# Expert layer on eight cores: sum of squares of h in another bank, scaled rows of wave 0 on GpSimd, the first routing split, a small first gather, the second output projection between earlier tiles

## The chip, the cores and the metric

One Trainium2 chip, all 8 cores. Each core works on its own 64 of the 512 tokens and computes the shared keys and values for itself; there is no traffic between cores. The metric is device microseconds of the slowest core.

## The reference

One decoder layer, float32, 512 tokens of width 1024:

```
a = rms_norm(x, ln1_g); proj = a @ w_in
o_n = nsa_attention(...)   # 8 heads: compressed, selected and windowed branch, gated
o_s = swa_attention(...)   # 8 heads, window 128, with sinks
h = x + concat(o_n, o_s) @ w_out
g = rms_norm(h, ln2_g)
q = (g @ peer_wq) -> 8 heads x 2 halves x 128
s = q . keys                      # 128 scores for each head and half
s1, i1 = top_k(s[..., 0, :], 16);  s2, i2 = top_k(s[..., 1, :], 16)
cs, ci = top_k(s1 + s2 over 16 x 16 pairs, 16);  e = i1 * 128 + i2
gate = softmax(cs)
out = sum over 8 heads x 16 experts of gate * gelu(g . u[e]) * v[e]
return rms_norm(h + out, lnf_g)
```

With 512 tokens all selected blocks are taken, so the selected branch is full causal attention. What weighs is the last part: each token reads 128 rows of u and 128 of v, 4 KB each.

## The kernel before, in words

**Tokens and waves.** A core's 64 tokens are two waves of 32 (WT). In the attention a wave's 32 tokens and 4 heads fill the 128 partitions. There are 12 attention steps (6 for each wave), numbered over waves, kinds (window, selected, windowed NSA) and head groups; `shift(n)`, `exponentials(n)`, `scale(n)`, `turn(n)`, `keep_turned(n)` and `weigh(s)` (two steps at once) are the stages of a step on VectorE, ScalarE, VectorE, TensorE, ScalarE and TensorE. `keep_out` moves the weighed values, `project_out(wave, b)` multiplies them by w_out in 8 blocks of 4 matmuls, `add_residual` makes h (h2 in the code).

**Peer part.** `turn_h`, `peer_queries`, `peer_scores` make the scores; one call of `peer_queries(wave, i)` (64 matmuls, L592) serves 4 heads of 32 tokens. `route(i)` on VectorE takes the top 16 of 16 x 16 in two halves of eight: the very best index first (L1125, semaphore best_found), the first eight (decode at L1095, semaphore routed), then the second eight. So the four routings give 4 x 16 columns of indices: TILES = 64 tiles. For one tile GpSimd issues one indirect DMA (L939), which puts one expert's u and v row (8 KB together) into each of the 128 partitions. `dot(n)` on VectorE (L1162) is u times the token's h, `tile(n)` on ScalarE the gelu (L833) and the spreading of the weight (L838), `weights(n)` on VectorE the gate's product (L1174), and `mix(n)` on TensorE (L637) adds weight times v into PSUM.

**h for the dots.** `scale_h(wave)` (L1258) multiplies h by the gain, one product for each quarter of the partitions, into a zeroed tile; `send_h` (L624) sums it over the partitions by a matmul, so that every partition holds its token's whole row, and `spread_h` copies it back. `square_h`, `sum_h` (L616), `finish_h` (L1002) and `root` (L890, on GpSimd) give the norm of h, which comes in only as a scale of the gelu and of the gates. `sum_h(0)` writes bank 3 and `peer_scores(0, 0)` writes the same bank, so the scores wait for `h_mean`.

**Slots.** Tiles land in 9 slots: five in v_rows, four in wo, the memory of w_out. Until the second output projection is done (semaphore out_made at 2) the four in wo are closed, so the first FEW = 8 tiles use slots 4 to 7 twice over. `free_slot(n)` makes the gather of tile n wait for the mixing of the tile that was in its slot, for out_made in tiles 8 to 11.

**Order.** Everything is ordered by hand: each engine has its own list, and semaphores join them. In the loops over tiles the lines `if n == ...` put other work between two tiles: on TensorE the rest of the attention of wave 1 after tiles 0 and 1, the second output projection after tiles 2 to 4, the queries and scores of wave 1 at 5 to 12; on VectorE the residual at 5, route(1) at 8, route(2) at 15, route(3) at 27. GpSimd's own list ahead of the gathers is two memsets of h_reps, `distances(1, g)` and `root`. SP issues the loads of weights; its list is not changed.

## Time and profile before

| | us |
|---|---|
| median of 3 runs (lowest, highest) | 318.73 (318.54, 318.95) |
| the profiled execution, whole | 316.72 |
| its span, core 4 (the slowest) | 314.9 |
| spans of cores 0 to 7 | 314.5, 314.4, 310.9, 313.2, 314.9, 312.5, 313.3, 310.9 |
| busy in core 4: TensorE, VectorE, ScalarE, GpSimd | 184.3, 179.4, 104.4, 104.2 |
| moved by DMA in core 4 | 97.52 MB, of which 67.11 MB on the software queue |

An execution is longer than its span by what lies around the first and the last instruction. The page of the profile cuts the span of the slowest core into 40 slices of 7.9 us; windows give the same for stretches that are asked for, with the busy time of each engine, the granted clock, the DMA engines' busy share and the GB/s. In a timeline a row is the start, the time taken, the engine, the line, the operation and its operands; in brackets stands how long the engine had been idle and what ended that.

### The profile page before, as it was taken

Reading aid. Unit: us, or ns where it says so; the run is one execution under the profiler, and the core shown is the slowest. Engines: PE = TensorE matmul, PEld = TensorE weight load, DVE = VectorE, ACT = ScalarE, POOL = GpSimd, SP = SyncE. Lnnn points to the kernel's source line nnn. Section 1 sums busy time; section 2 is a strip of 40 time slices with the busy share of each in tenths; the row PEclk is TensorE's granted clock in tenths of the full one; section 3 lists DMA queues with packets and bytes.
Section 4 is the critical chain, followed back from the end, with each engine's and each line's share of the span. In section 5 each row is a group of like instructions: output and inputs, shape, how many; then the busy total and the mean of one; then the engine's idle time right before and its main releaser. Section 6 shows DMA issues by size and latency. Waiting matters only on the chain.

```text
span 314.9 us, 4296 instructions; the slowest of 8 cores (310.9 to 314.9 us)
## 1 busy us (share of the span) xinstructions
PE 184.3 (59%) x1524; PEld 94.9 (30%) x1524; DVE 179.4 (57%) x524; ACT 104.4 (33%) x259; POOL 104.2 (33%) x93
## 2 busy tenths in 40 slices
PE   7799999999977673923950564056333324232250
PEld 6588897446444441411410110001000000000010
DVE  1756470076299755588379778957453534535530
ACT  3758073167322731111360331063212152211210
POOL 0101313424015135721350686075555323353000
PEclk9599999999999999585785555555555555555555
DMA  6999999999996989999999999999999999999950
GB/s 172 307 335 343 339 331 324 344 304 339 325 323 205 287 275 306 334 343 335 341 336 349 313 288 334 339 348 332 339 347 338 337 341 340 285 330 336 303 221 17
DMA packets 15285, 97.52 MB, mean 310 GB/s; under 512 B 1696, under 2 KB 2208, under 8 KB 6432
## 3 DMA queue, kind: packets, MB, share of 16 engines
q0 software_dynamic: 9792, 67.11, 64.0%
q1 hardware_dynamic: 5472, 30.14, 29.3%
q8 instruction: 12, 0.20, 0.3%
q14 instruction: 9, 0.07, 0.1%
HBM read 96.98 MB, written 0.26 MB: 309 GB/s over the span
## 4 chain that ended last, share of the span: by engine, by line
PE 34%; DMA 29%; DVE 16%; issue 11%; ACT 6%; POOL 2%; SPq 1%; POOLq 0%; DVEq 0%; ACTq 0%
DMA wo<-in_uv,expert 24%; PE ps L592 4%; DVE wo L1162 4%; DVE v_rows L1162 3%; PE ps L637 3%; DMA v_rows<-in_uv,expert 3%; PE ps L367 3%; PE ps L375 3%; PE ps L376 3%; PE ps L482 2%; DMA r<-in_xT 2%; ACT act_out L833 2%; PE ps L489 2%; PE ps L400 2%; PE ps L624 2%
## 5 line engine op out<-in xcount | busy, mean ns | idle before, releaser
L637 PE MATMUL ps<-v_rows,rstd_b 128*32 128x256 f32 x304 | 36.5, 567 | 62.9 <-ACT rstd_b L838 52.9
L939 POOL DMA_INDIRECT v_rows<-in_uv,expert x36 | 44.1, 1226 | 57.4 <-PE ps L637 44.2
L1162 DVE CUSTOM_DVE_ANT_0 v_rows<-v_rows,r 128x1024 f32<-128x1024 f32 x38 | 46.5, 1224 | 23.0 <-DMA v_rows<-in_uv,expert 22.5
L637 PE MATMUL ps<-wo,rstd_b 128*32 128x256 f32 x208 | 27.2, 614 | 50.1 <-ACT rstd_b L838 49.8
L833 ACT ACTIVATE act_out<-act_in,stat 128x1 f32<-128x1 f32 x64 | 18.9, 295 | 112.6 <-DVE act_in L1162 112.6
L939 POOL DMA_INDIRECT wo<-in_uv,expert x24 | 30.1, 1256 | 41.9 <-PE ps L637 34.8
L1162 DVE CUSTOM_DVE_ANT_0 wo<-wo,r 128x1024 f32<-128x1024 f32 x26 | 31.9, 1225 | 16.1 <-DMA wo<-in_uv,expert 15.2
L637 PEld LDWEIGHTS ps<-v_rows,rstd_b 128*32 128x32 f32 x304 | 7.7, 131 | 89.1 <-ACT rstd_b L838 84.6
L1174 DVE SCALAR_TENSOR_TENSOR wgt<-act_out,rgsum,gate 128x1 f32<-128x1 f32 x64 | 14.0, 220 | 32.1 <-ACT act_out L833 31.6
L838 ACT ACTIVATE rstd_b<-own,wgt 128x32 f32<-128x32 f32 x64 | 20.6, 321 | 20.4 <-DVE wgt L1174 19.0
L637 PEld LDWEIGHTS ps<-wo,rstd_b 128*32 128x32 f32 x208 | 5.2, 138 | 71.7 <-ACT rstd_b L838 68.2
L592 PE MATMUL ps<-r 128*32 128x256 f32 x256 | 17.5, 426 | 0.8 <-issue 0.8
L890 POOL TENSOR_TENSOR stat<-stat,half 128x1 f32<-128x1 f32 x4 | 2.5, 634 | 39.3 <-DVE stat L1002 39.3
L375 PE MATMUL ps<-x_lo,k_hi 128*128 128x512 f32 (+1 forms) x40 | 15.5, 395 | 0.0
L376 PE MATMUL ps<-x_hi,k_lo 128*128 128x512 f32 (+1 forms) x40 | 15.4, 392 | 0.0
L367 PE MATMUL ps<-x_hi,k_hi 128*128 128x512 f32 (+1 forms) x40 | 11.8, 408 | 3.5 <-ACT x_hi L743 3.5
L592 PEld LDWEIGHTS ps<-r 128*32 128x32 f32 x256 | 9.5, 123 | 8.8 <-issue 5.1
L720 ACT ACTIVATE r<-r,nmin 128x512 f32<-128x512 f32 (+1 forms) x12 | 7.7, 649 | 7.6 <-DVE nmin L1016 7.5
L385 PE MATMUL ps<-v_hi,x_hi 128*128 128x256 f32 (+2 forms) x32 | 9.9, 310 | 0.0
L386 PE MATMUL ps<-v_lo,x_hi 128*128 128x256 f32 (+2 forms) x32 | 9.5, 298 | 0.0
L387 PE MATMUL ps<-v_hi,x_lo 128*128 128x256 f32 (+2 forms) x32 | 9.5, 297 | 0.0
L367 PEld LDWEIGHTS ps<-x_hi,k_hi 128*128 128x128 f32 x40 | 7.7, 205 | 5.4 <-ACT x_hi L743 4.0
(180 smaller groups left out, 332.0 us busy)
## 6 DMA issues: line engine op xcount, KB each, us to landing
r<-in_wq SPq DMA_DIRECT2D x4, 2048.0 KB, 22.7
r<-in_w_q SPq DMA_DIRECT2D x8, 512.0 KB, 13.9
r<-in_w SPq DMA_DIRECT2D x2, 2048.0 KB, 16.8
wo<-in_w_out SPq DMA_DIRECT2D x1, 4096.0 KB, 18.8
r<-in_xT SPq DMA_DIRECT2D x8, 256.0 KB, 7.4
k_raw<-in_w_k SPq DMA_DIRECT2D x3, 512.0 KB, 9.1
r<-in_w_v SPq DMA_DIRECT2D x1, 1376.0 KB, 14.7
keys<-in_keys SPq DMA_DIRECT2D x1, 1024.0 KB, 17.8
```

Source lines behind the costliest of these rows:

```text
L367: pe.matmul(dst, k_hi[:, n % 2, k, :], x_hi[:, k, cols], start=(k == 0), stop=False)
L375: pe.matmul(dst, k_hi[:, n % 2, b, :], x_lo[:, b, cols], start=False, stop=False)
L376: mm = pe.matmul(dst, k_lo[:, n % 2, b, :], x_hi[:, b, cols], start=False, stop=(b == KD - 1))
L385: pe.matmul(dst, x_hi[:, k, ts], v_hi[:, k, 0:width], start=(k == 0), stop=False)
L386: pe.matmul(dst, x_hi[:, k, ts], v_lo[:, k, 0:width], start=False, stop=False)
L592: mm = pe.matmul(ps[hh * WT:(hh + 1) * WT, PQ_BANK[wave], 0:256], hT[:, b, c * WT:(c + 1) * WT], wq[2 * i + hh // 2][:, 2 * c + b, hh % 2 ...
L637: mm = pe.matmul(ps[c * WT:(c + 1) * WT, MIX_BANK[wave], 0:QUARTER], spread[:, n % 4, :], v_part(n)[:, c * QUARTER:(c + 1) * QUARTER], sta ...
L833: act.activation(act_out[:, n:n + 1], act_in[:, n:n + 1], ACT.Gelu_apprx_tanh, scale=stat[:, col:col + 1]).then_inc(S["geluded"], 1)
L838: act.activation(spread[:, n % 4, :], diag, ACT.Copy, scale=wgt[:, n:n + 1]).then_inc(S["spread_set"], 1)
L939: pool.indirect_dma_start(rows, None, table, bass.IndirectOffsetOnAxis(ap=at, axis=0)).then_inc(got, 16)
L1162: dve.tensor_tensor_reduce(u_part(n), u_part(n), h_reps[n // (TILES // 2)], 1.0, 0.0, ALU.mult, ALU.add, act_in[:, n:n + 1]).then_inc(S["d ...
L1174: dve.scalar_tensor_tensor(out=wgt[:, cols], in0=act_out[:, cols], scalar=rgsum[:, i:i + 1], in1=gate[:, i, s:s + BATCH], op0=ALU.mult, op ...
```

## The change

Six edits, all in the order of work and in where it runs; what is computed stays the same.

- H_SUM_BANK of wave 0 becomes bank 1 for bank 3, and `peer_scores(0, 0)` no longer waits for h_mean. `sum_h(0)` waits for the kept values of wave 0 in that bank, `weigh(3)` for h_mean.
- `scale_h(0)` moves from VectorE to GpSimd, ahead of its `root`. Each of its four products waits for the one before.
- `peer_scores` is split into `turn_queries` and `peer_scores`; `scores(5)` stands between the two for (0, 0).
- `route` is split into `route_first` and `route_second`; in the first routing `shift(10)` and `shift(11)` stand between them. ScalarE does `exponentials(10)` and `(11)` ahead of `keep_queries(1)`, and `scale(11)` follows the weights of tile 0.
- A small indirect DMA (row 0 of a view with 64 bytes a row, to each partition) is issued on GpSimd ahead of the first gather.
- On TensorE `turn(10)` stands ahead of `mix(0)`; the rest of the attention of wave 1 follows tile 0, and the second output projection tiles 1 to 3.

```diff
@@ -199,6 +199,7 @@
     tail = sb("tail", [P, 2, SPLIT], U32)
+    first_row, first_got = sb("first_row", [P, 1], U32), sb("first_got", [P, TOPK])
     gate, gsum, rgsum = sb("gate", [P, PAIRS, TOPK]), sb("gsum", [P, PAIRS]), sb("rgsum", [P, PAIRS])
@@ -233,8 +234,8 @@
-    small_in, own_in, tabs_in, v_in, w2_in, wo_in, keys_in, gains_in, out_done = (
-        sem(n) for n in ("small_in", "own_in", "tabs_in", "v_in", "w2_in", "wo_in", "keys_in", "gains_in", "out_done"))
+    small_in, own_in, tabs_in, v_in, w2_in, wo_in, keys_in, gains_in, first_in, out_done = (
+        sem(n) for n in ("small_in", "own_in", "tabs_in", "v_in", "w2_in", "wo_in", "keys_in", "gains_in", "first_in", "out_done"))
     xT_in, k_in, q_in, wq_in = sems("xT_in", KD), sems("k_in", 5), sems("q_in", KD), sems("wq_in", PAIRS)
@@ -246,7 +247,7 @@
              "pq_made pq_kept pq_turned pqT_kept s_made best_found routed tail_set gated gate_exp gate_sum dotted geluded weights_set "
-             "spread_set mixed f_squared f_summed f_mean f_rstd f_done dve_own").split()
+             "spread_set first_set mixed f_squared f_summed f_mean f_rstd f_done dve_own").split()
     S = {n: sem("s_" + n) for n in names}
@@ -259,7 +260,7 @@
     OUT_BANK = 3
-    H_SUM_BANK, HT_BANK, H_REP_BANKS = (3, 7), (4, 5), ((0, 4), (1, 7))
+    H_SUM_BANK, HT_BANK, H_REP_BANKS = (1, 7), (4, 5), ((0, 4), (1, 7))
     PQ_BANK, PQT_BANK, PS_BANK = (0, 2), (4, 5), (3, 4, 6, 3)
@@ -420,6 +421,7 @@
                     pe.wait_ge(S["oT_kept"], 2)
+                    pe.wait_ge(S["h_mean"], 1)
                 chunks = width // P
@@ -594,15 +596,16 @@
-            def peer_scores(wave, i):
+            def turn_queries(wave, i):
                 at = 2 * wave + i
                 mm.then_inc(S["pq_turned"], 1)
+
+            def peer_scores(wave, i):
+                at = 2 * wave + i
                 pe.wait_ge(S["pqT_kept"], at + 1)
-                if at == 0:
-                    pe.wait_ge(S["h_mean"], 1)
                 for c in range(2):
@@ -647,9 +650,11 @@
             peer_queries(0, 0)
+            pe.wait_ge(S["oT_kept"], 2)
             sum_h(0)
+            turn_queries(0, 0)
+            scores(5)
             peer_scores(0, 0)
-            scores(5)
             send_h(0)
@@ -657,27 +662,27 @@
             turn(9)
+            turn_queries(0, 1)
             peer_scores(0, 1)
             start_mix(0)
+            turn(10)
             for n in range(TILES):
                 if n == 0:
-                    turn(10)
                     turn(11)
-                if n == 1:
                     weigh(5)
                     weigh_compressed(1)
-                if n == 2:
+                if n == 1:
                     pe.wait_ge(S["gated"], 1)
                     project_out(1, PAIRS + 2)
-                if n == 3:
+                if n == 2:
                     project_out(1, PAIRS + 3)
                     project_out(1, 1)
-                if n == 4:
+                if n == 3:
                     project_out(1, 2)
@@ -686,12 +691,14 @@
                     sum_h(1)
+                    turn_queries(1, 0)
                     peer_scores(1, 0)
                 if n == 12:
+                    turn_queries(1, 1)
                     peer_scores(1, 1)
@@ -852,18 +859,18 @@
             keep_turned(7)
+            exponentials(10)
+            exponentials(11)
             keep_queries(1)
             keep_queries_turned(1)
-            exponentials(10)
-            exponentials(11)
             for n in range(TILES):
                     keep_turned(11)
-                if n == 2:
+                if n == 1:
                     act.wait_ge(S["attended"], 2)
@@ -882,6 +889,7 @@
             pool.memset(half[:, :], -0.5).then_inc(S["half_set"], 1)
+            pool.memset(first_row[:, :], 0).then_inc(S["first_set"], 1)
             pool.wait_ge(small_in, 16)
@@ -933,6 +941,19 @@
             distances(1, 1)
+
+            def scale_h(wave):
+                pool.wait_ge(gains_in, 16)
+                pool.wait_ge(S["h_zeroed"], WAVES)
+                pool.wait_ge(S["res_added"], wave + 1)
+                pool.wait_ge(S["t_n_set"], 2 * WAVES)
+                for c in range(4):
+                    rows = slice(c * WT, (c + 1) * WT)
+                    pool.tensor_tensor(h_reps[wave][rows, c * QUARTER:(c + 1) * QUARTER], h2[rows, wave, :], gain2[rows, :],
+                                       ALU.mult).then_inc(S["h_scaled"], 1)
+                    pool.wait_ge(S["h_scaled"], 4 * wave + c + 1)
+
+            scale_h(0)
             root(S["h_mean"], H_COL[0] + 1, S["h_rstd"])
@@ -947,6 +968,8 @@
+            pool.wait_ge(S["first_set"], 1)
+            gather(w["uv"].rearrange("e (c d) -> (e c) d", d=TOPK), first_got[:, :], first_row[:, :], first_in)
             pool.wait_ge(S["out_made"], 1)
@@ -966,6 +989,7 @@
                 gather(halves, v_part(TILES - SPLIT + k), tail[:, 1, k:k + 1], v_got[k])
+            pool.wait_ge(first_in, 16)
             root(S["f_mean"], F_COL[1] + 1, S["f_rstd"], 2)
@@ -1102,7 +1126,7 @@
-            def route(i):
+            def route_first(i):
@@ -1133,6 +1157,10 @@
+            def route_second(i):
+
+                sc = ps[:, PS_BANK[i], 0:2 * NK].rearrange("p (c n) -> p c n", c=2)
+                own_step.wait()
                 for c in range(2):
@@ -1253,6 +1281,7 @@
                 dve.wait_ge(S["h_zeroed"], WAVES)
+                dve.wait_ge(S["h_scaled"], 4)
                 for c in range(4):
@@ -1277,15 +1306,15 @@
             square_h(0)
-            scale_h(0)
             scale(6)
             scale(8)
+            scale(9)
             finish_h(0)
-            scale(9)
-            route(0)
+            route_first(0)
             shift(10)
             shift(11)
+            route_second(0)
             dve.wait_ge(S["h_spread"], 2)
@@ -1293,7 +1322,6 @@
                     scale(10)
-                    scale(11)
                 if n == 5:
@@ -1304,12 +1332,17 @@
                 weights(n)
+                if n == 0:
+                    scale(11)
                 if n == 8:
-                    route(1)
+                    route_first(1)
+                    route_second(1)
                 if n == 15:
-                    route(2)
+                    route_first(2)
+                    route_second(2)
                 if n == 27:
-                    route(3)
+                    route_first(3)
+                    route_second(3)
                 if n == TILES // 2 + 5:
```

## Rows read from the trace of the kernel before

**Rows 1.** The page's slices, 7.9 us each: granted clock, DMA share, GB/s.

```profile
PEclk9599999999999999585785555555555555555555
DMA  6999999999996989999999999999999999999950
GB/s 172 307 335 343 339 331 324 344 304 339 325 323 205 287 275 306 334 343 335 341 336 349 313 288 334 339 348 332 339 347 338 337 341 340 285 330 336 303 221 17
```

**Rows 2.** Busy time by windows, core 4; last row core 1.

```profile
94.00:98.00 4.00, 3.21 (x32) 1.77 (x34) 3.66 (x23) 1.72 (x4) 2.17 (x3) 1.00 0.18 68
100.00:108.00 8.00, 4.91 (x64) 3.40 (x61) 6.75 (x26) 5.17 (x13) 0.15 (x1) 1.00 0.98 290
108.00:116.00 8.00, 6.16 (x88) 3.82 (x92) 3.99 (x9) 3.31 (x11) 2.85 (x3) 1.00 0.89 297
116.00:124.00 8.00, 3.11 (x59) 1.46 (x48) 3.59 (x9) 1.23 (x4) 3.29 (x4) 1.00 0.98 293
...
132.00:176.00 44.00, 19.91 (x216) 8.10 (x212) 31.23 (x127) 11.49 (x30) 11.76 (x12) 0.69 0.99 339
176.00:192.00 16.00, 10.20 (x80) 1.81 (x72) 12.62 (x28) 5.54 (x18) 13.22 (x10) 0.50 0.97 303
...
100.00:124.00 24.00, 16.54 (x236) 9.14 (x226) 15.43 (x46) 9.80 (x27) 6.42 (x7) 0.96 0.97 324
```

**Rows 3.** Timeline, start of the stream: start us, us, engine, line, operation.

```profile
87.59 1.76 DVE L1258 TENSOR_TENSOR r<-own,gains 32x256 f32<-32x256 f32 x4
...
91.84 0.64 PE L608 MATMUL ps<-keys,q_peer 128*32 128x128 f32 x16 [1.42 <-DVE stat L1002]
...
92.54 0.50 DVE L1116 MAX8 top<-ps 128x8 f32<-128x128 f32 x2
...
93.74 0.16 DVE L1125 SCALAR_TENSOR_TENSOR expert<-topi 128x1 uint32<-128x1 uint32 x1
...
94.83 1.17 POOL L939 DMA_INDIRECT v_rows<-in_uv,expert  x1 [2.26 <-DVE expert L1125]
...
96.69 0.95 POOL L939 DMA_INDIRECT v_rows<-in_uv,expert  x1 [0.69 <-DVE expert L1095]
```

**Rows 4.** Timeline of GpSimd: gathers 4, 8 and 16.

```profile
109.15 0.95 POOL L939 DMA_INDIRECT v_rows<-in_uv,expert  x1 [9.00 <-PE ps L637]
...
121.06 0.95 POOL L939 DMA_INDIRECT wo<-in_uv,expert  x1 [3.77 <-PE ps L446]
...
138.98 0.95 POOL L939 DMA_INDIRECT v_rows<-in_uv,expert  x1 [5.94 <-DVE expert L1095]
```

**Rows 5.** GpSimd by form (one row), and VectorE's timeline (two rows).

```profile
L902 POOL TENSOR_TENSOR t_s<-v_rows,own 128x256 f32<-128x256 f32 x4 | 2.4, 614 | 11.5 <-DMA v_rows<-in_tabs 5.9 <-DVE nmin L1016 5.6
...
69.89 1.27 DVE L1038 TENSOR_SCALAR r<-r,rsum,gsig 128x512 f32<-128x512 f32 x1
...
74.60 0.55 DVE L1038 TENSOR_SCALAR r<-r,rsum,gsig 128x512 f32<-128x512 f32 x1
```

**Rows 6.** Timeline, first mixing; the second row is the chain's.

```profile
102.22 0.37 ACT L807 COPY q_rows<-ps 128x256 f32<-128x256 f32 x1 [5.59 <-PE ps L592]
...
104.16 1.41 ACT r L720 x4
...
105.88 1.28 ACT L833 ACT_TABLE_LOAD   x1
...
108.21 0.64 PE L637 MATMUL ps<-v_rows,rstd_b 128*32 128x256 f32 x8 [1.70 <-ACT rstd_b L838]
...
119.20 1.05 PE L446 MATMUL ps<-wo,x_own 128*32 128x256 f32 x16
```

**Rows 7.** Timeline, wave 1: queries, mean of h, second queries.

```profile
127.35 6.08 PE L592 MATMUL ps<-r 128*32 128x256 f32 x64
...
134.21 0.16 DVE L1002 TENSOR_SCALAR stat<-ps 128x1 f32<-128x1 f32 x1 [1.99 <-PE ps L616]
...
153.53 3.68 PE L592 MATMUL ps<-r 128*32 128x256 f32 x64
```

## The prediction

> **What bounds the kernel now.** I read the page first, for the row of DMA and GB/s in 40 slices [rows 1]. The reader is to see three stages: weights to about 94 us, a dip in slice 12 (counted from 0; 205 GB/s), and then expert rows until slice 38. The 64 tiles of expert rows are 67 MB on the software queue, and from there to the end the DMA is the busy thing, so the end is the end of that stream plus a tail of about 10 us (last mixing, norm, output), which the change does not touch.
>
> Then I read the stretches by windows [rows 2]. From 94 to 98 the DMA is 18% busy. From 100 to 124 it moves 290 to 297 GB/s, from 132 to 176 339 GB/s. One tile is 1.05 MB, so 3.1 us at 339 and 3.6 us at 293. So the stream has a price for every microsecond without work: the gap of 94 to 98, the thin rate of 100 to 124, and a second thin place at 176 to 192 (303). Only what fills one of these moves the end.
>
> Third, who releases the gathers: the timeline of the start [rows 3] and GpSimd's rows [rows 4]. The first gather waits for the routing of head group 0, gathers 4 to 7 for the mixing of tiles 0 to 3 (four slots only, since w_out holds the others), gathers 8 to 11 for the second output projection, gather 16 for the second routing.
>
> **The change part by part.**
>
> *Start of the stream.* (1) The four row-wise products of scale_h(0), 1.76 us, leave VectorE, which is busy almost without a break from 87.6 to 103.5. VectorE would be ready for the routing at 92.54 - 1.76 = 90.8. (2) But the routing also needs the scores. Before, TensorE held them until h_mean (one bank for both; the row's wait of 1.42 us names L1002) and ended at 91.84 + 0.64 = 92.48 [rows 3]. The wait goes, but scores(5), 1.13 us, now stands between the turning and them: the wait of 1.42 us began at 90.42, and 90.42 + 1.13 gives 91.6, end 92.2. So of 1.76 us only 0.25 reach the first gather: TensorE is late next. The same holds for routed(1) and gather 1 (96.69 to 96.44). (3) The small gather: gather 0 began 0.93 us after its index (93.90 to 94.83) and took 1.17 us; gather 1 began 0.27 us after its index and took 0.95 [rows 3]. If the difference, 0.88 us, is a first use of the instruction, the small gather takes it over in GpSimd's idle time: the root now comes at 90.9 and ends at 91.7, the small gather then ends at 91.7 + 0.93 + 1.17 = 93.8, where the index comes at 93.65. So it costs about 0.15 and saves 0.88, net 0.7. Ends: nothing, less the 0.15, if every gather after a pause pays, and 0.88. Its 8 KB are nothing beside 97 MB. Sum of the start: 0.25 + 0.7 = 0.95 us sooner; I take 0.9, ends 0.1 and 1.1. The stream was not full before 98, so this counts whole.
>
> Against part (3) speaks this. The Trainium skill, "DMA: Bandwidth & Descriptors", section "Anatomy of one DMA — SWDGE (gpsimd) path", gives each such DMA a fixed cost of about 2.0 us that is mostly the receipt of the last byte and is paid every time. By it a first small DMA saves the later ones nothing, and the start would be worth 0.25 less 0.15 us. The row shows a pause ahead of the instruction, which a receipt would not give.
>
> *scale_h on GpSimd.* Its four products are 32 x 256. The nearest row is 128 x 256 at 0.614 us [rows 5], so 2.5 us and some 0.3 for the waits between, from res_added at 84.35 to about 87.2. TensorE needs them at 92.2 for send_h(0), so 5 us cover them; without this cover each microsecond would delay the root and the small gather. In that time VectorE runs two shifts. What overlap can cost is one row: a scaling that takes 0.55 us took 1.27 us beside a GpSimd memset, so it stood 0.72 us still [rows 5]. The shifts read one operand from PSUM; square_h at 87.25 reads two from SBUF, and GpSimd is then just done. I take 0, ends 0 and 0.7 on VectorE, which has 1.4 us of slack before the scores.
>
> The Trainium skill, "SBUF — State Buffer", section "SBUF: two separate sides", calls the port pair an exclusive lock that VectorE's faster modes, and its operations with two SBUF inputs against a reading GpSimd, hold for the whole instruction. The 1.27 us row agrees. By it shifts would not collide, and square_h would by at most one product, which the slack absorbs.
>
> *First routing in two parts.* The two shifts of steps 10 and 11 (1.2 us) move from behind the routing into it. VectorE's sum is the same, so dot(0) comes at 103.4 for 103.55. What moves is ScalarE: exponentials 10 and 11 (1.41 us at 104.16) now run in its 5.59 us of idle time before 102.22 [rows 6]. The second half of the routing ends at 103.4, needed first by gather 8: covered by over 10 us.
>
> *First mixing.* Behind the second turned queries ScalarE went through exponentials, gate, table load (ends 107.16), gelu(0), and mix(0) ran at 108.21 [rows 6]. Without the 1.4 us, and with TensorE's second queries some 0.3 us sooner because send_h(0) no longer stands behind scores(5), the table load ends near 105.5; gelu 105.8; scale(10) has ended by then; wgt, spread, mix(0) at 106.6. So gather 4 goes at 107.5 for 109.15. Following the same chain, with turn(11), weigh(5) and weigh_compressed(1) now before mix(1), I get gathers 5, 6 and 7 at 110.9, 113.0 and 115.2, which is 1.4, 1.3 and 1.1 us sooner, 24 matmuls of the output projection being put ahead of mix(2) and 24 ahead of mix(3).
>
> *Refill.* With four slots the queue held only gathers 1 to 3 when gather 4 was issued at 109.15, and some of the 16 engines ran dry before it arrived: share 0.89 from 108 to 116, that is 0.9 us [rows 2]. 1.6 us sooner closes most of it: 0.7, ends 0.3 and 0.9.
>
> *Second output projection sooner.* It ended at 119.20 + 1.05 = 120.25 and gather 8 went at 121.06 [rows 4, 6]. Now the last 16 matmuls follow mix(3): end at about 115.9, gather 8 at 116.4, 4.6 us sooner. That deepens a queue that moves 293 GB/s. The slowest core says that a thin queue costs 46 GB/s, but core 1 with the same four slots moved 324 from 100 to 124 [rows 2]; so depth is not the whole of it. From 118 to 124, at 339 in place of 293, the gain is 6 x 46/339 = 0.8 us; by core 1's 324 it is 0.25. I take 0.5.
>
> **Sum.** 0.9 + 0.7 + 0.5 = 2.1 us. It arrives at the end only if the middle follows. From 131 to 205 VectorE sets the pace of refills, and its chain hangs on finish_h(1): TensorE's queries of wave 1 (6.08 us) start behind mix(6), VectorE waits until 134.21, then routes, and gather 16 goes at 138.98 [rows 4, 7]. Mix(6) hangs on the landing of tile 6, which comes the same 2.1 us sooner. So this chain moves along, and the thin place at 176 to 192 stays as large as it was. The profiled execution, 316.72 us (span 314.9 and 1.8 around it), would be 314.6. It stands 2.0 below the median 318.73; the gain taken off the median gives 316.6.
>
> **Rivals.**
>
> *The small gather saves nothing* (each gather after a pause pays, or it delays gather 0). For it: the 0.93 us are seen once only. Then 0.9 falls to 0.1 and the sum to 1.3: 317.4. Chance 0.2, same sign.
>
> *The middle does not follow.* If the wave 1 queries start no sooner, the gathers that land sooner find VectorE where it was and the thin place at 176 grows by what the start gave; all that stays is a few tenths: 318.6. For it: in the thin place VectorE is busy 12.62 of 16 us, so it and not the DMA is late there [rows 2]. Against: the chain above. Chance 0.13.
>
> *TensorE's clock turns the chain around* (slower). TensorE is granted 2.4 GHz until about 126 and 1.2 in the slice after [rows 1], where the first queries run; sooner projections leave it idle from 116 until the queries instead of from 120. If the second queries of wave 1, which took 3.68 us at 153.53, fall into a 1.2 GHz stretch like the first ones, they take 6.1 [rows 7]: +2.4 us on VectorE's chain, and the first ones can go from 6.08 to 6.8, +0.7. The thin place turns this into lost DMA time one to one: -2.1 + 3.1 = +1.0, that is 319.7. It decides from 2.1 us of such loss upwards. Against: ahead of the second queries stands send_h(1), which keeps TensorE busy in both kernels. Chance 0.07.
>
> *More than I count.* The first stage alone can't give much more: core 1 moves 324 GB/s from 100 to 124, so at 339 it saves 24 x 15/339 = 1.1 us there and 1.1 at the start, and it is only 0.5 us faster than the slowest core; it would hold the kernel to 2.7 us. But if the sooner projections have TensorE at full clock for the first queries of wave 1 (3.7 us for 6.08), VectorE's chain comes 2.4 us further forward and fills the thin place, worth 16 x 36/339 = 1.7 us. Then 2.1 + 1.7 = 3.8: 314.9. Chance 0.15.
>
> **How the numbers follow.** The forecast itself has 0.45. About 0.2% (0.64 us) is what a measurement of this kernel can tell from no change. Faster by more: 0.45 + 0.2 + 0.15 less a small part, 0.78. Within: 0.14. Slower by more: 0.08. The range reaches from 314.4 (the last rival and a little) to 318.3 (the small gather useless and half of the middle lost).
>
> **What would show it.** In the changed profile: no scale_h(0) rows on VectorE, four on GpSimd ending near 87.2; scores of routing 0 end at 92.2; a small gather at 91.9 and gather 0 within 0.3 us of its index, lasting 0.95; share from 94 to 98 well above 0.18; table load ended by 105.6 and mix(0) at 106.6; gather 8 at 116.4; over 310 GB/s from 108 to 124; finish_h(1) at 132; the same 303 GB/s around 176 to 192. Wrong it would be if gather 0 still paused 0.9 us, if finish_h(1) stood at 134, or if the queries at 153 took 6 us.

## The result, and the profile after

The changed kernel takes 315.28 us (median of 6 runs, 314.55 to 316.75), the kernel before 318.71 in the same set (6 runs). The ratio is 0.9897, 95% interval [0.987, 0.9924]: 3.4 us faster, where 2.1 were forecast. Two later sets put the same two kernels at 0.9949 [0.993, 0.9968] and 0.995 [0.9928, 0.9973], which is 1.6 us. All three intervals lie below 1, and the first does not meet the other two. Medians of different sets are not compared below. Each experiment is compared with the kernel before in its own set. Executions in which some cores ran several us longer at a lower clock than the rest (the slow state) are left out of every ratio.

The profiled execution took 315.25 us. Its slowest core is core 0 with a span of 313.5 us; the spans of the eight go from 308.4 to 313.5, where before they went from 310.9 to 314.9. First the page's slices: granted clock, DMA share, GB/s.

```profile
PEclk9798899999997996765995555555555555555555
DMA  6999999989997989999999999999999999999950
GB/s 176 290 321 330 341 334 312 336 289 347 326 349 231 291 281 312 331 348 340 337 338 337 344 326 330 344 327 321 343 331 344 332 344 335 338 328 335 315 195 17
```

Next the windows of core 0, with the columns of [rows 2]: stretch, length, busy time of TensorE, its weight loads, VectorE, ScalarE and GpSimd, then granted clock, DMA share and GB/s.

```profile
94.00:98.00 4.00, 2.17 (x15) 1.11 (x13) 3.69 (x19) 1.95 (x5) 1.92 (x3) 1.00 0.62 172
100.00:108.00 8.00, 7.21 (x95) 5.08 (x88) 6.45 (x28) 3.78 (x9) 0.79 (x1) 0.87 0.99 291
108.00:116.00 8.00, 7.13 (x112) 4.24 (x113) 4.85 (x11) 3.48 (x11) 3.33 (x3) 1.00 0.91 276
116.00:124.00 8.00, 2.54 (x36) 0.75 (x28) 3.58 (x9) 1.23 (x4) 5.92 (x6) 0.70 0.99 315
...
176.00:192.00 16.00, 9.79 (x76) 1.87 (x80) 12.45 (x30) 5.55 (x19) 13.09 (x9) 0.50 0.99 330
```

Against [rows 1, 2] the dip in slice 12 is less deep (231 for 205). The stretch of the four slots is as thin as ever here: 291 and 276 GB/s, with shares 0.99 and 0.91. Single cores mislead, however. Over all eight cores the window from 100 to 124 us moves 308 GB/s for 288 before, and the one from 124 to 132 moves 334 for 315. From 176 to 192 the mean is 320 for 322, unchanged.

Now the timeline of core 0, from the residual of wave 0 to the second gather.

```profile
85.04 0.42 DVE L1267 TENSOR_TENSOR own<-own,ps 128x256 f32<-128x256 f32 x1 [0.91 <-PE ps L448]
85.69 3.14 POOL L952 TENSOR_TENSOR r<-own,gains 32x256 f32<-32x256 f32 x4 [10.35 <-DVE own L1267]
...
88.36 0.75 DVE L1021 CUSTOM_DVE_ANT_0 rstd_b<-own 128x256 f32<-128x256 f32 x1
...
92.52 0.64 PE L611 MATMUL ps<-keys,q_peer 128*32 128x128 f32 x16
...
93.13 1.18 POOL L960 DMA_INDIRECT first_got<-in_uv,first_row  x1 [0.25 <-issue]
93.23 0.50 DVE L1140 MAX8 top<-ps 128x8 f32<-128x128 f32 x2 [1.05 <-PE ps L611]
...
94.43 0.16 DVE L1149 SCALAR_TENSOR_TENSOR expert<-topi 128x1 uint32<-128x1 uint32 x1
...
95.41 0.95 POOL L960 DMA_INDIRECT v_rows<-in_uv,expert  x1 [1.10 <-DVE expert L1149]
...
97.33 0.95 POOL L960 DMA_INDIRECT v_rows<-in_uv,expert  x1 [0.98 <-DVE expert L1119]
```

The reader sees the four products on GpSimd, VectorE waiting 1.05 us for TensorE's scores, and the small gather at 93.13 with the long instruction (1.18 us). Gather 0 now takes 0.95 us, but still starts 0.82 us after its index ends (94.59 to 95.41).

Then the second queries of wave 0, the table load, the first mixing and gather 4 of the same core:

```profile
98.22 5.35 PE L594 MATMUL ps<-r 128*32 128x256 f32 x64 [1.26 <-issue]
...
104.23 1.23 DVE L1190 CUSTOM_DVE_ANT_0 v_rows<-v_rows,r 128x1024 f32<-128x1024 f32 x1
...
105.85 1.28 ACT L840 ACT_TABLE_LOAD   x1
...
108.26 0.64 PE L640 MATMUL ps<-v_rows,rstd_b 128*32 128x256 f32 x8
...
109.20 1.37 POOL L960 DMA_INDIRECT v_rows<-in_uv,expert  x1 [8.42 <-PE ps L640]
...
117.81 1.57 POOL L960 DMA_INDIRECT wo<-in_uv,expert  x1 [0.42 <-issue]
```

And the first queries of wave 1 with the mean of h, and gather 16:

```profile
127.51 4.55 PE L594 MATMUL ps<-r 128*32 128x256 f32 x64
...
132.84 0.16 DVE L1026 TENSOR_SCALAR stat<-ps 128x1 f32<-128x1 f32 x1 [0.74 <-PE ps L619]
...
137.61 0.95 POOL L960 DMA_INDIRECT v_rows<-in_uv,expert  x1 [7.76 <-DVE expert L1119]
```

The prediction had named marks. The residual of wave 0, which no edit touches, ended 1.1 us later in this core than in core 4 of before (85.46 for 84.35). Less these 1.1 us the small gather stands at 92.0 (forecast 91.9), the scores end at 92.1 (92.2), the table load at 106.0 (105.6), mix(0) is at 107.2 (106.6), gather 8 at 116.7 (116.4) and finish_h(1) at 131.7 (132). Gather 0 still paused 0.82 us, which the prediction had named as a sign of being wrong.

Two slowest cores of two profiles are not one core twice, so I took the marks of all eight cores from their timelines and averaged them. "tile 6" is the landing of its last row, "queries" the time of the 64 matmuls of the first queries of wave 1, from the start of the first to the end of the last. "finish_h(1)" is the row of the mean of h of wave 1, as at 132.84 above; "end" is the landing of the last expert rows. These come from one profile for each kernel. The last column does not: it is the mean span of the eight cores over all executions that count in a set, less the same of the kernel before in that set, with a standard error of 0.1 to 0.2 us (the first comparison has no spans for the kernel before). The kernels of the next section are in the same table.

| | ratio to before | gather 0 | gather 4 | tile 6 | gather 8 | queries | finish_h(1) | end | span | mean span, all |
|---|---|---|---|---|---|---|---|---|---|---|
| before | 1 | 94.0 | 108.3 | 122.3 | 120.3 | 6.1 | 133.3 | 303.6 | 313.1 | 0 |
| changed | 0.9897 | 94.7 | 107.5 | 121.4 | 117.0 | 5.3 | 131.9 | 301.9 | 311.4 | none |
| e1 no small gather | 0.9935 | 93.3 | 106.2 | 120.2 | 116.2 | 5.3 | 130.7 | 300.7 | 310.1 | -1.5 |
| e2 projection late | 0.9952 | 93.3 | 107.2 | 120.8 | 119.7 | 5.9 | 131.9 | 301.7 | 311.2 | -0.9 |
| e3 scale_h on VectorE | 0.9949 | 94.0 | 107.3 | 121.2 | 116.6 | 5.2 | 131.6 | 301.3 | 310.9 | -1.2 |
| e4 routing whole | 1.0009 | 92.9 | 108.4 | 122.4 | 117.2 | 5.5 | 133.0 | 302.7 | 312.3 | +0.1 |
| c1 changed again | 0.9949 | 93.6 | 108.4 | 122.4 | 117.3 | 4.8 | 132.4 | 303.1 | 312.7 | -1.0 |
| e5 projection alone | 0.9997 | 93.7 | 108.2 | 122.5 | 116.9 | 5.6 | 133.3 | 303.6 | 313.1 | +0.1 |
| e6 one wait | 0.9973 | 93.0 | 107.3 | 121.5 | 116.6 | 5.8 | 132.4 | 302.6 | 312.1 | -0.9 |
| e8 split alone | 0.9994 | 93.8 | 107.4 | 121.3 | 120.4 | 6.7 | 133.3 | 303.7 | 313.1 | -0.5 |
| c2 changed again | 0.995 | 93.2 | 107.1 | 121.3 | 116.0 | 5.5 | 131.9 | 301.7 | 311.3 | -1.2 |
| e9 all sooner | 0.9923 | 92.3 | 106.6 | 120.6 | 115.4 | 5.4 | 131.1 | 301.0 | 310.4 | -1.6 |
| e10 the two alone | 0.9949 | 93.5 | 106.8 | 120.6 | 115.9 | 5.6 | 131.5 | 301.6 | 310.9 | -1.1 |
| e11 without the two | 0.9994 | 93.8 | 108.5 | 122.1 | 120.5 | 6.2 | 133.3 | 302.9 | 312.4 | 0.0 |

Changed against before, the mean span is 1.7 us shorter, and 1.4 of that is there at finish_h(1). From there to the end both take 170.0 to 170.3 us. So the two profiled executions (316.72 and 315.25) are 1.5 us apart, about the 1.6 us of the later sets, and the 3.4 us of the medians are in no trace.

### The profile page after: what moved, and what is told of

Its sections match the earlier page's. It is cut to its first block, busy times and chain, and to the rows that moved or that the text cites. A ratio compares the mean times of both kernels' runs of the same rounds, so it can differ in the third digit from the quotient of the medians.

```text
span 313.5 us, 4301 instructions; the slowest of 8 cores (308.4 to 313.5 us)
## 1 busy us (share of the span) xinstructions
PE 185.0 (59%) x1524; PEld 95.8 (31%) x1524; DVE 178.2 (57%) x520; ACT 104.6 (33%) x259; POOL 112.4 (36%) x99
## 4 chain that ended last, share of the span: by engine, by line
DMA 39%; PE 37%; DVE 10%; ACT 4%; issue 4%; POOL 3%; SPq 1%; POOLq 0%; ACTq 0%; DVEq 0%
DMA wo<-in_uv,expert 28%; DMA wo<-in_uv,tail 6%; PE ps L594 5%; PE ps L640 4%; DMA v_rows<-in_uv,expert 3%; PE ps L376 3%; PE ps L368 3%; PE ps L377 3%; PE ps L484 2%; DMA r<-in_xT 2%; DVE wo L1190 2%; PE ps L491 2%; PE ps L401 2%; PE ps L627 2%; PE ps L448 2%
## 5 line engine op out<-in xcount | busy, mean ns | idle before, releaser
L960 POOL DMA_INDIRECT wo<-in_uv,expert x24 | 32.6, 1358 | 35.7 <-PE ps L640 32.2
```

The lines of the kernel that those rows point to most:

```text
L960: pool.indirect_dma_start(rows, None, table, bass.IndirectOffsetOnAxis(ap=at, axis=0)).then_inc(got, 16)
```

## The experiments

Three sets of four, each against the kernel before. Median of before: 316.19 us in set one, 317.62 in set two, 316.17 in set three. Means over the cores are those of the table. I'd call a ratio told apart from 1 where its interval excludes it. The row "before" of the table is one profile of the first comparison, with a mean span of 313.1; over all executions that count, the kernel before had 312.4, 313.3 and 312.0 in the three sets. So a mark of set three against that row looks up to 1 us better than it is, and the last column is the fair one.

### Set one: one part taken back at a time

**e1: without the small gather.**

```diff
-            gather(w["uv"].rearrange("e (c d) -> (e c) d", d=TOPK), first_got[:, :], first_row[:, :], first_in)
...
-            pool.wait_ge(first_in, 16)
```

> The changed kernel without the small gather. Theory: in the changed profile gather 0 still starts 0.82 us after its index (0.94 before), so the small gather has taken over little. Without it gather 0 should take 1.17 us for 0.95 and start about 0.1 us later; its first bytes come 0.2 to 0.3 us later and the time is 0.2 to 0.4 us longer than the changed kernel's, a ratio to the kernel before of 0.990 to 0.991. Rival (my prediction's term of 0.7 us): the small gather carries most of the start, and the ratio is 0.992 or more, with gather 0 more than 1.5 us behind its index.

Measured 0.9935 [0.9904, 0.9966]. That is no worse than the changed kernel's 0.995 of the other sets, and outside the 0.990 to 0.991 expected; the rival's 0.992 or more came, but not its pause of over 1.5 us (0.93 in core 4). Gather 0 is back at 1.17 us (core 4, first row below). The small gather is worth nothing that can be measured; if anything finish_h(1) comes sooner without it.

```profile
94.33 1.17 POOL L960 DMA_INDIRECT v_rows<-in_uv,expert  x1 [2.65 <-DVE expert L1146]
96.19 0.95 POOL L960 DMA_INDIRECT v_rows<-in_uv,expert  x1 [0.69 <-DVE expert L1116]
```

**e2: tile loops as before, the rest changed.**

```diff
-            turn(10)
             for n in range(TILES):
                 mix(n)
                 if n == 0:
+                    turn(10)
                     turn(11)
+                if n == 1:
                     weigh(5)
                     weigh_compressed(1)
-                if n == 1:
+                if n == 2:
                     pe.wait_ge(S["gated"], 1)
...
```

> The changed kernel with the loops over tiles ordered as before: turn(10) and turn(11) after mix(0), the rest of the attention after tile 1, the projection after tiles 2 to 4. Theory: the larger part of the gain is here. Gather 8 goes some 37 us after the residual of wave 0 instead of 32.7, the stream ends 1.2 to 1.8 us later than in the changed kernel: ratio 0.994 to 0.996. Rival (depth of the queue does not matter, only the first refill does): gather 4 keeps its place within 0.7 us and the ratio stays at 0.990 to 0.992.

Measured 0.9952 [0.9919, 0.9984]. Gather 8 goes at 119.7, nearly as late as before, and the gain is still there: finish_h(1) at 131.9. So the sooner projection can't be the whole, and its own share isn't visible here. The ratio lies in the expected range, but the changed kernel's own 0.995 lies there too, so it is no support for the theory that the projection is the larger part.

**e3: scale_h(0) back on VectorE.**

```diff
-            scale_h(0)
             root(S["h_mean"], H_COL[0] + 1, S["h_rstd"])
...
             square_h(0)
+            scale_h(0)
             scale(6)
```

> The changed kernel with the four products of wave 0 back on VectorE. Theory: TensorE's scores are ready before VectorE then, so the routing starts 1.0 to 1.3 us later than in the changed kernel (1.76 us less VectorE's 1.05 us of waiting, less the 0.33 us that square_h lost beside GpSimd, plus nothing else), and everything behind it moves by 0.4 to 0.8 us: ratio 0.991 to 0.993. Rival: the routing is bound by TensorE either way and nothing moves: ratio 0.990 with the routing within 0.2 us of its place.

Measured 0.9949 [0.9922, 0.9977]. The move is worth nothing that can be measured; neither the theory's 0.991 to 0.993 nor the rival's 0.990 came. Core 0:

```profile
86.17 0.42 DVE L1020 CUSTOM_DVE_ANT_0 rstd_b<-own 128x256 f32<-128x256 f32 x1
86.52 1.76 DVE L1287 TENSOR_TENSOR r<-own,gains 32x256 f32<-32x256 f32 x4
```

square_h takes 0.42 us without GpSimd beside it and 0.75 with it.

**e4: first routing whole, ScalarE's order as before.**

```diff
             route_first(0)
+            route_second(0)
             shift(10)
             shift(11)
-            route_second(0)
...
-            exponentials(10)
-            exponentials(11)
             keep_queries(1)
...
             keep_queries_turned(1)
+            exponentials(10)
+            exponentials(11)
```

> The changed kernel with the first routing whole, the two shifts behind it, and exponentials 10 and 11 behind the second turned queries. Theory: gather 4 moves back by 1.0 to 1.5 us, because ScalarE has the two exponentials ahead of the table load again, and the end by 0.3 to 0.9 us: ratio 0.991 to 0.993. Rival: gather 4 is bound by TensorE's second queries and their weights, and moves by less than 0.4 us: ratio 0.990.

Measured 1.0009 [0.998, 1.0039]. The whole gain is gone. Gather 4 goes at 108.4 and finish_h(1) is at 133.0, both about as late as before, though gather 0 starts 1.1 us sooner (0.6 of it with the residual of wave 0) and gather 8 3.1 us sooner. The loss is larger than the 0.3 to 0.9 us expected.

### Set two: the parts alone

The unchanged changed kernel (c1) ran as the anchor: 0.9949.

> The changed kernel itself, as the anchor of its group: the first four experiments ran without it. All theories: a ratio to the kernel before of 0.988 to 0.993. If the small gather is worth 0.1% or less, its ratio lies within 0.002 of the kernel without it (0.9935).

**e5: the kernel before with the projection edit alone** (e2's diff the other way round, on the kernel before).

> The kernel before with the sooner output projection alone (turn(10) ahead of mix(0), the rest of the attention after tile 0, the projection after tiles 1 to 3). Theory, after the whole routing had taken the entire gain away: turn(10) ahead of mix(0) now waits behind ScalarE's late exponentials, so gather 4 stays at 25 to 26 us after the residual of wave 0 while gather 8 comes 2 to 3 us sooner; the ratio is 0.997 to 1.001. Rival (my prediction's terms added up independently): 0.5 us of gain, ratio 0.998, with gather 4 unchanged and gather 8 4.6 us sooner.

Measured 0.9997 [0.9968, 1.0025]. Gather 8 goes 3.4 us sooner, yet the rows of tile 8 have landed at 129.1 us in both kernels (mean of the cores), and those of tile 6 at 122.5 for 122.3. Windows of its core 4:

```profile
108.00:116.00 8.00, 7.33 (x107) 4.17 (x109) 3.68 (x9) 2.73 (x9) 3.31 (x4) 0.81 0.94 299
116.00:124.00 8.00, 2.82 (x30) 0.77 (x22) 4.38 (x10) 1.23 (x4) 5.87 (x7) 0.69 1.00 336
```

A deeper queue does move more here, 336 GB/s for the 293 of [rows 2], and still nothing of it reaches the end, since finish_h(1) stands at 133.3.

**e8: the kernel before with the split routing alone** (e4's diff the other way round, on the kernel before).

> The kernel before with the first routing in two parts alone, exponentials 10 and 11 ahead of the second queries, everything else as before. Theory: this is the part that brings gather 4 forward, by 1.0 to 1.5 us, and by itself gives a third to a half of the gain: ratio 0.994 to 0.997. Rival (the parts only work together): gather 4 moves by 1 us or more and the ratio still lies above 0.998, because gather 8 waits for the late projection.

Measured 0.9994 [0.9966, 1.0022]. Gather 4 goes 0.9 us sooner, tile 6 lands 1.1 us sooner (121.3, as in the changed kernel) and tile 8 1.3 us sooner (127.8), but nothing is left at the mean finish_h(1), 133.3. In this profile the first queries of wave 1 took 6.70 us in the mean, for 6.08 before, because of cores 2 and 3 (9.09 and 12.27 us). First core 0, where the queries follow mix(6) directly, then core 3:

```profile
126.40 1.08 PE L637 MATMUL ps<-v_rows,rstd_b 128*32 128x256 f32 x8 [2.41 <-ACT rstd_b L838]
127.25 4.83 PE L592 MATMUL ps<-r 128*32 128x256 f32 x64
```

```profile
125.35 3.22 PE L592 MATMUL ps<-r 128*32 128x256 f32 x34
128.95 0.38 PE L592 MATMUL ps<-r 128*32 128x256 f32 x1 [0.38 <-issue]
130.67 0.38 PE L592 MATMUL ps<-r 128*32 128x256 f32 x1 [1.34 <-issue]
131.55 0.38 PE L592 MATMUL ps<-r 128*32 128x256 f32 x1 [0.51 <-issue]
133.26 0.38 PE L592 MATMUL ps<-r 128*32 128x256 f32 x1 [1.33 <-issue]
134.10 3.19 PE L592 MATMUL ps<-r 128*32 128x256 f32 x25 [0.47 <-issue]
```

TensorE stands still five times for 0.4 to 1.3 us with nothing that the profile shows to wait for. That core's finish_h(1) came at 138.4, and it is the slowest of the eight (317.5 us). Why it stood still is open.

So this run does not show that the split alone is worth nothing. In the six other cores finish_h(1) came at 132.1, where the same six had 133.6 before, 133.3 in e5 and 132.5 in c1. It is not this profile alone: over all executions that count, the eight cores of e8 were 0.5 us shorter in the mean than those of before in the same set (standard error 0.2), and the six without cores 2 and 3 were 0.7 us shorter, for 0.8 in c1. Cores 2 and 3 were chosen after seeing the profile, so that is a strong hint and no proof. The time is that of the slowest core, and there the gain did not arrive.

**e6: one wait in place of three ahead of gather 0.** The prediction put the pause ahead of gather 0 down to a first use. In the changed kernel the first use is over, and the pause is still there. GpSimd waits there for three semaphores, two of them set long before.

```diff
-            pool.wait_ge(S["out_made"], 1)
-            pool.wait_ge(S["t_n_set"], 2 * WAVES)
             pool.wait_ge(S["best_found"], 1)
```

> The changed kernel without the two waits for out_made and the distances ahead of gather 0; both have been waited for by then through the residual and scale_h(0). Theory: the pause between index and gather 0 (0.82 us) is a separate wait instruction of GpSimd, which stands only where a gather waits for more than one semaphore: gather 0 then starts 0.27 us after its index, 0.55 us sooner, and the time is 0 to 0.4 us shorter than the changed kernel's. Rival (the pause belongs to the first full gather, cold): it stays at 0.8 us.

Measured 0.9973 [0.9952, 0.9994]. Core 3, the index (its end 93.12) and gather 0:

```profile
92.96 0.16 DVE L1147 SCALAR_TENSOR_TENSOR expert<-topi 128x1 uint32<-128x1 uint32 x1
...
93.39 0.95 POOL L960 DMA_INDIRECT v_rows<-in_uv,expert  x1 [0.55 <-DVE expert L1147]
```

The pause is 0.27 us for 0.82: it was the waits, as expected. The time is not better for it than the anchor's 0.9949, where 0 to 0.4 us were expected.

### Set three: does the product of two parts carry the gain?

**e10: the kernel before with e5's and e8's edits together, nothing else.**

> The kernel before with two edits of the change alone: the first routing in two parts (ScalarE's exponentials 10 and 11 ahead of keep_queries(1)) and the second output projection one tile sooner with the turns and weighings ahead of it. Nothing of bank, scale_h or small gather. Each of the two alone gave 0.9994 and 0.9997. Theory A (the gain is a product of these two: the split brings mix(0) forward, the projection then passes this on to the residual and the queries of wave 1): ratio 0.994 to 0.997, finish_h(1) in the mean over cores 1.5 us or more sooner than before's 50.3 us after the residual, tile 31 landing 1.5 us sooner. Rival B (the gain is the sooner start of the stream, scale_h and bank): no better than 0.998, and the tile 31 within 0.7 us of before.

Measured 0.9949 [0.993, 0.9968], the ratio of the changed kernel itself. Gather 0 goes 0.5 us sooner, 0.4 of it with the residual of wave 0 that no edit touches (82.6 for 83.0); gather 4 goes 1.5 us sooner, tile 6 lands 1.7 us sooner, finish_h(1) comes 1.8 us sooner and the end 2.0. Counted from the start of the residual, finish_h(1) is 1.4 us sooner, just short of the 1.5 expected; and in the mean span of all executions the gain is 1.1 us, as large as the changed kernel's 1.2 in the same set. Core 1, the slowest of its profile, with the second queries of wave 0 ahead:

```profile
96.17 3.66 PE L592 MATMUL ps<-r 128*32 128x256 f32 x64 [0.17 <-issue]
...
106.01 1.44 POOL L938 DMA_INDIRECT v_rows<-in_uv,expert  x1 [7.23 <-PE ps L637]
...
131.67 0.16 DVE L1001 TENSOR_SCALAR stat<-ps 128x1 f32<-128x1 f32 x1 [2.46 <-PE ps L616]
```

**e11: the complement,** the changed kernel with e2's and e4's edits: bank, scale_h on GpSimd (with scale(9) ahead of finish_h(0)), scores(5) ahead of the scores, and the small gather are left.

> The complement: the changed kernel with the routing whole and the loops over tiles as before; what is left is the bank, scale_h(0) on GpSimd, scores(5) ahead of the scores, and the small gather. Theory A: nothing of the gain is left in the time, 0.998 to 1.001, although gather 0 goes 0.5 us sooner after the residual. Rival B: 0.994 to 0.997.

Measured 0.9994 [0.9976, 1.0012]. Without the split and the projection, the other four of the six edits are worth nothing together, and finish_h(1) is where it was. Core 1, the slowest, shows what moves gather 4 beside the edits, and the two windows under it the clock:

```profile
99.61 5.67 PE L594 MATMUL ps<-r 128*32 128x256 f32 x64 [3.81 <-issue]
...
112.23 0.94 POOL L961 DMA_INDIRECT v_rows<-in_uv,expert  x1 [12.68 <-PE ps L640]
```

```profile
95.80:99.60 3.80, 0.00 (x0) 0.02 (x1) 3.63 (x21) 0.00 (x0) 2.84 (x3) 0.65 0.67 237
99.60:105.30 5.70, 5.69 (x65) 2.98 (x66) 4.50 (x17) 0.00 (x0) 0.00 (x0) 0.64 1.02 293
```

The last packet of the load of wq, which these queries wait for, landed at 99.1 us in this core; in core 1 of e10 it was 95.7. The queries started behind it at 99.61 and 96.17. In e11 TensorE did nothing for 3.81 us, the granted clock fell to a mean of 0.65 (part at 2.4, part at 1.2 GHz), and the same 64 matmuls took 5.67 us for 3.66. Gather 4 is 6.2 us later than in e10's core 1; 3.4 of that is the later start of the queries, 2.0 their length, and the remaining 0.8 lies behind them, where ScalarE has the two exponentials again.

**c2: the changed kernel again,** as the anchor.

> The changed kernel unaltered, as the anchor of this group. 0.990 to 0.995 of before; all theories alike.

Measured 0.995 [0.9928, 0.9973], 314.61 us.

**e9: e1's and e6's edits, and the scores ahead of scores(5).**

```diff
             turn_queries(0, 0)
-            scores(5)
             peer_scores(0, 0)
+            scores(5)
             send_h(0)
```

> The changed kernel without the small gather, with one wait in place of three ahead of gather 0, and with the scores of routing 0 directly behind the turned queries (scores(5) behind them). Forecast: gather 0 within 0.35 us of its index and 0.5 to 0.9 us sooner after the residual than in the changed kernel. Theory A (what the start gives is passed on only as far as TensorE's second queries and the tile loop follow): 0.990 to 0.995, not to be told from the changed kernel. Rival B (the start counts whole, as the prediction's sum has it): 0.002 to 0.003 below the changed kernel of this group.

Measured 0.9923 [0.9892, 0.9953], 313.67 us (6 runs, 313.34 to 314.92), the lowest median of its set and 0.9 us below c2. Gather 0 goes at 92.3 for 93.2, finish_h(1) comes at 131.1 for 131.9, the end at 301.0 for 301.7. After the residual gather 0 is 1.1 us sooner than in c2, more than the 0.5 to 0.9 expected. The marks go the way of the time, but the interval still meets that of c2.

## Why the prediction held, and which of its steps did not

The sign and the range were right: 315.28 us lies in 314.4 to 318.3, below the forecast of 316.6. Against the other two sets' 1.6 us the sum of 2.1 was 0.5 too large, against the first's 3.4 it was 1.3 too small. The working behind it holds in part only, and that the sum comes near is in part luck: two of its three terms, 0.9 for the start and 0.5 for the deeper queue, did not show as such, while the first queries of wave 1, left to a rival, took 0.8 us less in the changed profile.

**Start of the stream.** Counted from the end of the residual of wave 0, gather 0 goes at 10.6 us in before and at 9.9, 10.4 and 10.0 in the three profiles of the changed kernel: 0.2 to 0.6 us sooner for the 0.9 forecast. "Of 1.76 us only 0.25 reach the first gather: TensorE is late next" was right in kind: VectorE stands 1.05 us and waits for the scores. Step (3) fell. The small gather took over the longer instruction (1.17 to 0.95), but of its 0.88 us, 0.66 were the pause, and that was the waits: behind three of them 0.93 us passed before and 0.82 with the small gather ahead, behind one 0.27 (e6) and, without a small gather, 0.30 (e9). The rival that it saves nothing is the case, by e1. By the rule that the prediction took from the Trainium skill, "DMA: Bandwidth & Descriptors", section "Anatomy of one DMA — SWDGE (gpsimd) path", that each such DMA has its fixed cost, a small one ahead saves nothing. The trace agrees in what the time did, but the reason that its rows show is another: the waits, and 0.22 us of the instruction that only the first one pays.

**"This counts whole."** This was the larger error. e4 has gather 0 1.1 us sooner than before and a time of 1.0009; e3 has it where it was (94.0) and a time of 0.9949, the changed kernel's. VectorE does not ask for tile 0 before its own routing is done (dot(0) at 104.23 has no wait ahead of it), and the fifth gather hangs on mix(0), not on the first landings. With four slots a sooner start only runs the queue dry sooner unless gather 4 moves as well; this last is argued from the order, no run shows it by itself.

**scale_h on GpSimd.** Its four products took 0.73 us each, 3.14 together with the waits between them, for 2.8 in my sum, well under cover. square_h lost 0.33 us beside it. By the Trainium skill, "SBUF — State Buffer", section "SBUF: two separate sides", one product could hold it up at most; the trace agrees, 0.33 us is under the 0.73 of one. Net effect on the time by e3: none that can be measured.

**First mixing, refill.** The step was right in kind, and its edit is in every kernel that gained. The split takes 1.4 us out of ScalarE's way. Gather 4 was forecast 1.6 us sooner. In the changed kernel it is 0.8 sooner, in c2 1.2, in e10 1.5, in c1 not at all; there the 0.9 us at finish_h(1) came from shorter first queries (4.8 for 6.1). The three kernels without the split have it at 108.2 to 108.5, and none of them gained (e4, e5, e11); of those with it all did in the time but e8, and e8 did in its mean span. The scatter is that of the second queries: 4.54 us in the mean of the changed kernel, 5.36 in c1, 4.18 in e10, for 4.10 before. They start when the load of wq has landed or when TensorE gets to them. In before it got there last, 0.24 us idle in the mean; in c1 it stood 2.36 us for the load. Of the 112 blocks of the 14 profiles 37 ran at a mean granted clock of 0.55 to 0.73, each behind 1.1 to 3.8 us without work, and took 5.45 us in the mean. That is no rule: another 21 came behind 1.1 to 2.6 us without work and had the full clock, and 31 took over 4.3 us at the full clock, standing still in between. The forecast had the second queries 0.3 us sooner and had not asked what ends their wait.

**Deeper queue.** The term of 0.5 us is not there. e5 has 3.4 us of the 4.6 us forecast for gather 8 and none of the gain. Nor does the sooner projection move what the queries of wave 1 wait for: tile 6 lands at 122.5 in e5 for 122.3 before. The residual of wave 1 ends at 121.1 in before, 121.7 in e5 and 120.4 in both e8 and e10, and TensorE goes to these queries straight from mix(6) in all 112 cores. What the projection adds beside the split is not settled. In the time e10 gains 0.5% and e8 nothing; but core 2 or 3 was the slowest in 7 of the 11 executions of e8 that count, and e2, which has the split and the four other edits but not the projection, is at 0.9952. In mean spans the projection beside the split would be worth 0.6 us (e10 1.1, e8 0.5, of two different sets), with a standard error of 0.25.

**"It arrives at the end only if the middle follows."** This is the step that explains the rest, and the prediction named its chain rightly from the landing of tile 6 on: mix(6), queries, finish_h(1). The size was off: tile 6 was to land 2.1 us sooner, and landed 1.0 us sooner in the changed kernel, 1.1 in c2 and no sooner in c1. In the 14 profiles, 112 cores in all, tile 6 landed 14.0 us after gather 4 (standard deviation 0.8), the queries began 4.3 us after that (0.4), finish_h(1) stood 0.8 us behind their end (0.1), and the stream ended 170.0 us after finish_h(1) (0.9; 168.3 to 172.2), while finish_h(1) itself lay anywhere from 128.1 to 138.4. So in these profiles two things set the time, when gather 4 goes and how long the first queries take. The correlation of finish_h(1) with the end is 0.88, no better than that of gather 16, which follows it; that of the landing of tile 6 is 0.80, of gather 4 0.71, of gather 8 0.58, of gather 0 0.23, of the residual of wave 0 0.09. The rival of the middle is what happened to e5: gather 8 moved, gather 4 and tile 6 did not. In e8 tile 6 moved, and the queries of two cores took it back. That is an observation over kernels and cores; no run moved finish_h(1) by itself.

**The clock.** No chain was turned around. The second queries of wave 1 took 3.64 us in core 0, and the first ones 4.55 for the 6.08 of [rows 7], with a granted clock of 0.80 for 0.60. Their mean went from 6.08 to 5.29, part of the rival "more than I count", but not to 3.7.

**What stays open.** Why the medians of the first comparison are 3.4 us apart. The kernel before took 316.72 us in its profiled execution and 318.7 in the median of that comparison, 316.2 to 317.6 in the later sets; the changed kernel took 315.25 and 315.28, and 316.1 and 314.6 in the later sets. So the surplus lies with executions of the kernel before that no trace shows. Nor does one profile for each kernel say how much of a difference between two rows of the table is the kernel: c1 and c2 are the same kernel and 1.4 us apart in mean span, though the kernel before is also 1.3 us apart between their two sets. Why TensorE stands still inside a block of queries, as in two cores of e8, is open. The scores ahead of scores(5) were not tried alone, so e9's 0.9 us is not divided among its three edits.

## What to carry to other kernels

Find the one event after which two versions of a kernel run in step, here the norm of the second wave, follow its chain back to the first thing that an edit moves, here gather 4, and judge each edit by what it does to that; a gather that goes sooner, or a fuller queue, is worth nothing by itself. Take parts back one at a time and add them one at a time: here the split of the first routing is in every kernel that gained, and none gained without it. Then look at all cores before calling an edit worthless: e8 alone gave 0.9994 in the slowest core and 0.5 us in the mean of the eight. The small gather can go.

## What the runs showed of the hardware

- Ahead of an indirect DMA that GpSimd issues behind three waits, 0.82 us passed from the end of the last event waited for to the start of the DMA instruction; behind one wait, 0.27 us (e6). The other two had been set long before.
- The first indirect DMA instruction of a program took 1.17 or 1.18 us where the one behind it took 0.95, even with 64 bytes a row. Later ones took 0.94 to 2.0.
- 64 matmuls of 256 columns took 3.66 us right behind other work, 5.67 us after 3.81 us without any, at a granted clock of 0.64. Three such blocks of e6 took 3.66 us at the full clock after 2.3 to 2.6 us without work.
- TensorE stood still up to 1.34 us at a time inside such a block with nothing in the trace to wait for; the block took up to 12.27 us (e8, core 3).
- Products of 32 x 256 on GpSimd took 0.73 us each, where 128 x 256 took 0.61 [rows 5]; a VectorE instruction that reads SBUF beside it took 0.75 us for 0.42.
